# Rebuilding the norm and the state-space scan of a two-block network inside the first block's program

**Profile.** One profiled execution on the slowest core, in us unless ns is written; L12 is line 12 of the kernel. 1 busy time (PEld: TensorE's weight loads), 2 busy tenths in 40 slices (PEclk: granted clock), 3 DMA queues, 4 the chain that ended last, 5 costly groups with the idle time before them and its releaser, 6 DMA issues. The chain is left out here.

```text
span 1493.7 us, 20042 instructions; the slowest of 8 cores (1470.8 to 1493.7 us)
## 1 busy us (share of the span) xinstructions
PE 1274.0 (85%) x7822; PEld 1070.8 (72%) x7822; DVE 826.2 (55%) x1634; ACT 512.4 (34%) x1008; POOL 124.2 (8%) x162
## 2 busy tenths in 40 slices
PE   5799998999877899999977999702567999999998
PEld 4677765777765667777655877502556999999997
DVE  3667854345774788787855656483974222053220
ACT  5622334455442245454655322142011211112111
POOL 0000000000002000100000000062650000000000
PEclk8999989899998999999998999955777999999999
DMA  7465740314655012121034755329995888888884
GB/s 228 135 191 170 217 139 17 109 60 141 208 178 177 31 60 61 64 73 61 33 109 140 242 188 188 108 105 189 228 204 148 255 297 285 290 291 284 294 286 161
DMA packets 105659, 248.03 MB, mean 166 GB/s; under 512 B 17878, under 2 KB 50518, under 8 KB 104408
## 3 DMA queue, kind: packets, MB, share of 16 engines
q1 hardware_dynamic: 98108, 221.29, 49.5%
q0 software_dynamic: 7456, 25.45, 4.8%
HBM read 220.73 MB, written 25.97 MB: 165 GB/s over the span
## 5 line engine op out<-in xcount | busy, mean ns | idle before, releaser
L230 PE MATMUL half<-hH,wH 128*128 128x512 f32 x576 | 241.6, 419 | 17.5 <-ACTq L590 5.2
L230 PE MATMUL half<-hH,wL 128*128 128x512 f32 x576 | 230.2, 400 | 0.0
L230 PE MATMUL half<-hL,wH 128*128 128x512 f32 x576 | 230.1, 399 | 0.0
L2566 PE MATMUL tail_acc<-tail_h,tail_ring 128*128 128x131 f32 (+1 forms) x1792 | 202.0, 274 | 0.0
L2566 PEld LDWEIGHTS tail_acc<-tail_h,tail_ring 128*128 128x128 f32 x1792 | 201.5, 190 | 0.0
L230 PEld LDWEIGHTS half<-hH,wH 128*128 128x128 f32 x576 | 111.9, 194 | 47.0 <-issue 21.8
L230 PEld LDWEIGHTS half<-hH,wL 128*128 128x128 f32 x576 | 111.3, 193 | 25.1
L230 PEld LDWEIGHTS half<-hL,wH 128*128 128x128 f32 x576 | 112.0, 194 | 22.3 <-issue 1.2
L2528 DVE TENSOR_TENSOR tail_scaled<-tail_acc,tail_rstd 128x131 f32<-128x131 f32 (+3 forms) x112 | 32.9, 294 | 126.0 <-PE tail_acc L2566 125.3
L2566 PE MATMUL tail_acc<-tail_g,tail_ring 128*128 128x128 f32 (+1 forms) x832 | 96.4, 275 | 0.0
L2566 PEld LDWEIGHTS tail_acc<-tail_g,tail_ring 128*128 128x128 f32 x832 | 94.7, 191 | 0.0
(11 more groups left out here) (380 smaller groups left out, 2315.6 us busy)
## 6 DMA issues: line engine op xcount, KB each, us to landing
tail_ring<-in_w_ffn_in SPq DMA_DIRECT2D x88, 512.0 KB, 4.8
y_mlstm<-in_w_ada SPq DMA_DIRECT2D x42, 512.0 KB, 6.3
w_stage<-in_w_in SPq DMA_DIRECT2D x36, 512.0 KB, 5.0
tail_ring<-in_w_ffn_out SPq DMA_DIRECT2D x32, 512.0 KB, 5.3
y_mem<-in_w_ada SPq DMA_DIRECT2D x30, 512.0 KB, 5.3
out_w_ada<-in_w_ada SPq DMA_DIRECT2D x24, 512.0 KB, 4.6
tail_ring<-in_conv_w_in SPq DMA_DIRECT2D x24, 512.0 KB, 4.7
tail_ring<-in_ssm_w_out SPq DMA_DIRECT2D x16, 512.0 KB, 7.6
```

The source lines that it names most:

```text
L230: last = pe.matmul(bank(n, c0, c1), w[:, b, k * P:(k + 1) * P], s["rhs"](x, k)[:, c0:c1], start=(k == 0 and w is self.wH and x == 0), stop ...
L2566: last = pe.matmul(acc[t % NACC][:, s["c0"]:c1], ring[:, n % RING, j * P:(j + 1) * P], s["rhs"][:, k, s["c0"]:c1], start=(k == 0), stop=(k ...
```

**Starting point.**

| what | us |
|---|---|
| median of the runs shown | 1489.71 |
| the profiled execution, its own time | 1495.54 |
| its span, slowest core (core 6) | 1493.7 |
| spans of the 8 cores | 1470.8 to 1493.7 |
| PE busy | 1274.0 (85%) |
| DVE busy | 826.2 (55%) |
| ACT busy | 512.4 (34%) |
| POOL busy | 124.2 (8%) |
| last matmul of the output projection ends | 957.6 |
| first matmul of the tail starts | 1153.18 |

**Reference program.**

```
    x = x + y                       # end of the first block
return rmsnorm(x, final_g)
...
    h = modulate(rms_norm(x, norm1_g[i]), sh1, sc1)
    bu_re = jnp.einsum('blgh,gph->blgp', u, bbar_re)
    bu_im = jnp.einsum('blgh,gph->blgp', u, bbar_im)
    _, _, xr, xi = lax.associative_scan(_ssm_combine, (a_r, a_i, bu_re, bu_im), axis=1)
    y = (jnp.einsum('ghp,blgp->blgh', c_re.astype(f32), xr)
         - jnp.einsum('ghp,blgp->blgh', c_im.astype(f32), xi))
    y = y.reshape(bsz, seqlen, D_MODEL) + d.astype(f32) * h.astype(f32)
    y = jax.nn.gelu(y).astype(h.dtype)
```

**Patch.** The blocks `norms` and `scan` are gone. One function, `state_space`, is written into the first block's program, so no barrier lies between the projection, the norm and the scan.

- **Picking on PE.** ACT makes eight 128x128 matrices `apart`, the identity times `pick[c]` (L1247 in the new file). PE adds up the eight stretches in PSUM: of x in `select_x` (64 matmuls), of u in `select_u` (8 for each pass) and of the states in `select_states` (8 for each pass). POOL does no arithmetic any more.
- **No h for the own stretch.** The term d times h is put into the Toeplitz kernel as a diagonal, by 32 small matmuls in `ScanPrep`.
- **Layout in HBM.** `ScanPrep` also writes the finished Toeplitz tiles, by 64 DMAs on POOL from HBM to HBM, so that a pass loads them in one DMA. Tables of a pass are one DMA too; the row of decays is now made by ACT from `kept`.
- **Inputs pass by pass.** Each pass has its own buffers. U of a pass is loaded when the two tiles of `s_in` that it needs are stored. These stores are issued by POOL.
- **Outputs of two passes at a time.** Two passes write into four column tiles of the PE array (rows 0, 32, 64 and 96 of PSUM), then 8 transposes of 128x128 and three gelus serve four tiles of y.
- **ACT tables.** The Ln table is loaded before the last square, the gelu table after the own stretch's rstd.

```diff
-                                                 self.ca[:, part, q * NQ:q * NQ + P], start=(part == 0), stop=(part == 1))
+                                                 self.ca[:, part, q * NQ:q * NQ + P], start=(part == 0), stop=False)
+                            last = pe.matmul(o[0:2 * GROUP_W, 0:GROUP_W], self.env["ident"][:, q * 2 * GROUP_W:(q + 1) * 2 * GROUP_W],
+                                             self.d_apart[:, r % 2, :], start=False, stop=True)
...
+            c.ts(dve, self.d_apart[:, r % 2, :], self.same[:, :], self.env["c_"]("ssm_d_2", r), ALU.mult)
...
+            pool.wait_ge(self.k_out, 32 * (r + 1))
+            tz_d = part(env["tz_d"], r)[0].rearrange("p (g c) -> p g c", c=P)[:, 2 * q0:2 * (q0 + QPART), :]
+            kernel = k_d.rearrange("h q e c -> h (q e) c")[:, 2 * q0:2 * (q0 + QPART), :]
+            for n in range(STEP):
+                pool.dma_start(tz_d[n * GROUP_W:(n + 1) * GROUP_W], kernel[:, :, n * GROUP_W:n * GROUP_W + P]).then_inc(self.tz_out, 16)
...
-        sp.wait_ge(env["diff_gate"].mul, 2 * HEADS)
+        sp.wait_ge(stream.done, last_half)
...
+        for c in range(CORES):
+            act.activation(p.apart[:, c, :], env["ident"][:, :], ACT.Copy, scale=env["pick"][:, c:c + 1]).then_inc(p.picked, 1)
...
+        act.activation(p.idle[:, :], eps[:, 0:1], ACT.Ln)
+        square(KD - 1)
...
-        for m in range(KD - 2, KD):
-            add_square(m)
+        add_square(KD - 2)
+        select_x(pe, p, env, 0)
+        add_square(KD - 1)
...
+def select_x(pe, p, env, n):
+    banks = (env["halves"][0][:, :], env["halves"][1][:, :], env["four"][:, 0:BANK])
+    k0, k1 = X_BANKS[n]
+    pe.wait_ge(p.picked, CORES)
+    pe.wait_ge(p.added, 2 * KD if n == len(X_BANKS) - 1 else 2 * KD - 4 + n)
+    for k in range(k0, k1):
+        for c in (*range(1, CORES), 0):
+            h0 = 0 if c else HALO
+            o = (k - k0) * W
+            last = pe.matmul(banks[n][:, o + h0:o + W], p.apart[:, c, :], p.x1[:, k, c * OWN + h0 - HALO:(c + 1) * OWN],
+                             start=(c == 1), stop=(c == 0))
+    last.then_inc(p.selected, 1)
...
-    def turns(self, sp, r):
-        tables = self.env["tab_d"][r].rearrange("p i (q c) -> p i q c", c=TURNS)
-        sp.dma_start(self.tab[:, r % 2, :, :, :], tables[:, :, :, 0:NSTEP]).then_inc(self.landed["tab"][r % 2], 16)
-        sp.dma_start(self.turn_w[:, r % 2, :, :, :], tables[:, 0:2, :, NSTEP:]).then_inc(self.landed["tab"][r % 2], 16)
-
-    def outputs(self, sp, r):
-        sp.dma_start(self.ca[:, r % 2, :, :], self.env["ca_d"][r]).then_inc(self.landed["ca"][r % 2], 16)
-        kernel = self.env["k_d"][r].rearrange("h q e c -> h (q e) c")
-        for n in range(STEP):
-            sp.dma_start(self.Tz[n * GROUP_W:(n + 1) * GROUP_W, r % 2, :, :],
-                         kernel[:, :, n * GROUP_W:n * GROUP_W + P]).then_inc(self.landed["tz"][r % 2], 16)
...
-                for n, c in enumerate(range(HERE, CORES)):
-                    pool.wait_ge(rest, 1 + 2 * n)
-                    pool.tensor_tensor(x_part[:, :, :], x1[:, :, c * OWN - HALO:(c + 1) * OWN],
-                                       pick[:, c:c + 1].unsqueeze(2).to_broadcast([P, KD, W]), ALU.mult).then_inc(rest, 1)
-                    pool.wait_ge(rest, 2 + 2 * n)
-                    pool.tensor_tensor(x_rest[:, :, :], x_rest[:, :, :], x_part[:, :, :], ALU.add).then_inc(rest, 1)
...
-                    before = "clear"
-                    for c in range(CORES):
-                        i0 = 0 if c else 2
-                        c0 = c * OWN_C - 2 + i0
-                        dve.wait_ge(*W_.after(before, r))
-                        dve.scalar_tensor_tensor(out=st_w[:, :, :, i0:WC], in0=st[:, :, :, c0:c0 + WC - i0], scalar=pick[:, c:c + 1],
-                                                 in1=st_w[:, :, :, i0:WC], op0=ALU.mult, op1=ALU.add).then_inc(W_.sem, 1)
-                        before = f"st{c}"
...
+        def inputs(r):
+            h = env["h_d"].rearrange("(g h) n c -> n h g c", h=GROUP_W)[:, :, r * NG:(r + 1) * NG, :]
+            sp.wait_ge(h_stored[r], 16 * KT)
+            for n in range(STEP):
+                sp.dma_start(U[r][n * GROUP_W:(n + 1) * GROUP_W, :, :], h[STEP - 1 - n]).then_inc(in_landed[r], 16)
...
+        sp.wait_ge(p.w_lo, KD)
+        g(0)
+        sp.wait_ge(p.done, 2 * KD - 2)
+        g(1)
+        sp.wait_ge(env["modulation"].summed, env["modulation"].n)
+        tables(0)
+        sp.wait_ge(p.done, 2 * KD)
+        sp.wait_ge(turns.out, 16 * PREP_PARTS)
+        inputs(0)
+        tables(1)
+        inputs(1)
+        g(2)
+        inputs(2)
+        sp.wait_ge(p.summed, KD)
+        tables(2)
+        inputs(3)
+        sp.wait_ge(prep.tz_out, 16 * STEP * PREP_PARTS)
+        g(3)
+        sp.wait_ge(*NA.after("rstd_w"))
+        sp.wait_ge(x_scaled, KD)
+        tables(3)
+        outputs(0)
+        outputs(1)
+        sp.wait_ge(TU, 2)
+        outputs(2)
+        outputs(3)
+        sp.wait_ge(TV, PASSES)
...
+        for k in range(KD):
+            pool.wait_ge(*NA.after(f"shift{k}"))
+            pool.dma_start(env["h_d"][k * P:(k + 1) * P].rearrange("p n c -> p (n c)"), shifted[k // 4][:, k % 4, :]).then_inc(h_stored[k // KT], 16)
...
+        def select_states(r):
+            pe.wait_ge(*V.after("s_im", r))
+            if r:
+
+                pe.wait_ge(*B.after("m3", r - 1))
+            o = st_sum.rearrange("p (i q c) -> p i q c", i=2, c=WC)
+            for c in (*range(1, CORES), 0):
+                i0 = 0 if c else 2
+                c0 = c * OWN_C - 2 + i0
+                last = pe.matmul(o[:, :, :, i0:WC], apart[:, c, :], st[:, :, :, c0:c0 + WC - i0], start=(c == 1), stop=(c == 0))
+            last.then_inc(TS, 1)
...
+        def place(half, s, i):
+
+            r, g = 2 * half + s // KT, s % KT * KD + i
+            return r, g, accY[i // 4][s * SLOT:s * SLOT + WC, i % 4 * P:(i % 4 + 1) * P]
+
+        def from_u(half, s, i):
+            r, g, o = place(half, s, i)
+            pe.matmul(o, u_w[:, r, g, :], Tz[r][:, g, :], start=True, stop=False)
+
+        def from_states(half, s, i, part):
+            r, g, o = place(half, s, i)
+            return pe.matmul(o, z_w[:, r % 2, part, g // 2, g % 2, :], ca[r][:, part, g // 2 * NQ + GROUP_W:(g // 2 + 1) * NQ],
...
+        select_x(pe, p, env, 1)
+        select_x(pe, p, env, 2)
+        pe.wait_ge(*NA.after("x2"))
+        inputs(0)
+        select_u(0)
+        pe.wait_ge(*NA.after("square"))
+        for k in range(KD):
+            last = pe.matmul(total_w, ones[:, :], sq_w[:, k, :], start=(k == 0), stop=(k == KD - 1))
+        last.then_inc(own_total, 1)
+        inputs(1)
+        select_u(1)
+        pe.wait_ge(*NA.after("ln_w"))
+        select_states(0)
+        inputs(2)
+        select_u(2)
+        select_states(1)
+        inputs(3)
+        select_u(3)
+
+        select_states(2)
+        for half in range(2):
+            pe.wait_ge(out_landed[half], 16 * 4)
+            pe.wait_ge(AU, 2 * (half + 1))
+            if half:
+
+                pe.wait_ge(AG, 3)
+                select_states(3)
+            pe.wait_ge(*B.after("im1", 2 * half + 1))
+            for i in range(KD):
+                for s in range(SLOTS):
+                    from_u(half, s, i)
+                for part in range(2):
+                    for s in range(SLOTS):
+                        last = from_states(half, s, i, part)
+            last.then_inc(TY, 1)
+            turn_y(half)
...
+        for k in range(4):
+            shift(k)
+        take_x(0, accY[0])
+        shift(4)
+        shift(5)
+        take_x(1, accY[1])
+        shift(6)
+        shift(7)
+        take_x(2, env["four"])
+        act.wait_ge(*NA.after("x2"))
+        act.activation(sq_w[:, :, :], xw[:, :, :], ACT.Square).then_inc(NA.sem, 1)
+        decays(0)
+        decays(1)
+        take_u(0)
+        act.wait_ge(own_total, 1)
+        act.activation(rw[:, :], total_w, ACT.Ln, scale=1.0 / D, bias=eps[:, 0:1]).then_inc(NA.sem, 1)
+        act.wait_ge(*NA.after("ln_w"))
+        act.activation(rw[:, :], rw[:, :], ACT.Exp, scale=-0.5).then_inc(NA.sem, 1)
+        act.activation(p.idle[:, :], eps[:, 0:1], ACT.Gelu_apprx_tanh)
+        take_u(1)
+        decays(2)
+        take_u(2)
...
+        def back(r):
+
+            dve.wait_ge(TS, r + 1)
+            if r:
+                dve.wait_ge(*B.after("im1", r - 1))
+            if r + 1 < PASSES:
+
+                dve.wait_ge(*V.after("im", r + 1))
+            w = lambda x: x.rearrange("p (a c) -> p a c", a=PARTS)
+            for n, (s, c) in enumerate(((0, 0), (1, 1), (1, 0), (0, 1))):
+                dve.tensor_tensor(w(b_w[:, n, :]), w(st_sum[:, s * QPAIRS * WC:(s + 1) * QPAIRS * WC]), tab[r][:, :, c, TAB_ALL:TAB], ALU.mult).then_inc(B.sem, 1)
+            dve.wait_ge(*B.after("m3", r))
+            if r >= 2:
+
+                dve.wait_ge(TY, 1)
+            for i, op in enumerate((ALU.subtract, ALU.add)):
```

(16 more changed lines are left out.)

556 lines of the change are left out of this document (211 added, 345 removed).

**After the run.** Run time went down by 4.6%.

The changed kernel takes 1421.62 us (median), the kernel before 1489.76 in the same set: ratio 0.9543, 95% interval 0.9526 to 0.9561, 68 us or 4.6% less. Forecast were 1425 and a range from 1404 to 1450. The later kernels ran in three sets, each on one chip, and the granted clock wandered more there; ratios have intervals of ±0.004 to ±0.010, so beside them I give the **stretch**: the time from the start of the projection's last matmuls to the tail's first matmul, read from each core's timeline of PE and averaged over the eight cores. It is 195.7 us before and 123.0 after (119.9 to 125.2 on single cores). What follows it takes 337.5 to 339.2 us in the changed kernel and 337.6 to 340.5 before, so the gain lies in the stretch.

A forecast was written before the change was run, and what follows sets the result against it. The 195.6 us between projection and tail bound the kernel, as a chain over several engines. Tail start 1082.9 - 1153.2, plus 5.4 of preparation, gives -64.9: 1430.6 profiled, 5.8 lower as median, so 1425; range 1404 to 1450.

The forecast's parts named there:

- first inputs: Start of the scan's pass 0: U landed and PE's first input matmul at 990, inputs formed in 5.5 us by 995.5.
- DVE's chain: In the scan: DVE's rotations, scans and rotations back until the states of pass 2 stand, 42.0 us, to 1037.5.
- the first half: Output matmuls of passes 0 and 1: start at 1045 when their loads land, take 11.1 us, end at 1056.1.
- between the halves: After the first output half: 1.3 + 4.5 us to 1061.9, then PE's state pick 3.7 and DVE's rotation back 2.2.
- the second half: Output matmuls of the last two passes on PE: 11.1 us, ending at 1078.9.
- Join: From the projection's end into the norm: no drain between, `both` ready at 971.2 and not at 979.8.
- DMA's chain: Stores and loads after 976: 58 us, to 1034; then Toeplitz and ca of passes 0 and 1 land by 1045.
- Outputs: In the scan: 96 output matmuls a half on four column tiles, 0.116 us each, 11.1 us a half.
- the rival of full overlap: Output matmuls on four column tiles overlap fully: 12 us less, time 1413; chance 0.12.
- Last pick: PE's picking of the states after the last pass's scans, ahead of the second output half: 3.7 us.
- Preparation: `ScanPrep` ahead of the projection: 32 added matmuls cost PE 5.4 us; POOL needs 6.2 of a 16.25 us gap.
- the rival that made the kernel slower: POOL's new stores in the preparation hold back DVE; at 3.5 us for each small DMA, time 1535; chance 0.03.

**Why the prediction was right, and where it missed.**

Forecast were -64.9 us, measured -68.1 by the medians and 1495.54 - 1422.87 = -72.7 by the profiled executions. On their slowest cores the way from the projection's end to the tail took 122.3 us, forecast 125.3 (before 195.6). The 3.0 us between them are a sum of misses that nearly cancel: first inputs +7.6, their length and DVE's chain +0.2 each, no wait of the first half for its loads -3.6, the first half -5.7, between the halves +3.3 (the slow last pick), the second half -4.1, behind it -0.9. What was right is the path: join, U, DVE's chain, outputs. That its length came out within 3 us, with terms missed by up to 7.6, is luck.

- **Join: right.** `both` was ready at +13.8 us (forecast +13.6). The drain is off the path; the kernel with its own block gave back 7 to 10 us, more than the 6.7 I had for it, and not by the drain alone.
- **First inputs: mis-sized.** Forecast +32.4 for the first input matmul, measured +40.0 on core 2. Tile 1 was shifted 1.0 us later than forecast. Its store left 2.5 us after that (POOL's row at 982.05, idle 3.58), on every core; so it does in every kernel in which POOL issues the stores, but for the one with its own block and the one without POOL's 64 copies (0.3 us). What POOL waits for there stays open. From U's issue to the inputs it was 14.5 us for the 10.5 that I had, an issue of 3.77, a landing of 4.9 and 1.8 for the stores beside it. Without stores it still takes 11.3 on the mean, as U moves 1 MB at 121 GB/s, and the stores add 3.6.
- **DVE's chain: right.** From 1005.32 to the states of pass 2 at 1047.5 it is 42.2 us, and so it is on all eight cores; forecast 42.0.
- **DMA's chain: right in time, wrong in who waits.** Pass 3 waited for DVE and not for its loads, as forecast. Toeplitz and ca of passes 0 and 1 were to land at +87.4. They landed at +87.5 on core 2, and at +84 to +95 on the eight cores (+90 on the mean). U's first load left 3.6 us late, and the higher rates (222 and 360 GB/s in the windows above, for 149 and 306) made up for it. The first half was to wait for them. As the first inputs were 7.6 us late, DVE's chain came last on five cores, core 2 among them, and the first half began behind the pick at +91.7; on the other three (1, 5 and 7) it began within 0.1 us of the landing. So the two chains end close together: on core 2 only 4.2 us lay between them. Repacking Toeplitz carries this: without it the first half waits 7.0 us for its loads on the mean.
- **Outputs: the term that was mis-sized.** I took 0.116 us a matmul, 11.1 us a half, because the two records of a fp32 matmul wait for each other. Measured 5.43 and 7.04 on core 2, the second in part at the lower clock. With four tiles in rotation the other tiles fill that wait too: one, two and four tiles give 19.9, 10.25 and 5.43. This was the rival of full overlap, to which I gave 0.12; its mechanism was right, though its time of 1413 was not reached, as the first inputs were late. "TensorE: Matmul & The Clock Gate", in the Trainium skill's section on array tiling, reports 2.38 times for three tiles; here four gave 3.7 times (19.9 / 5.43); three were not run.
- **Last pick: mis-sized.** 6.48 us for 3.7, after 3.88 us of standing still, most of it at the lower of the two clock levels. I had priced PE's clock for the first inputs (5.5 us, measured 5.55) and not here.
- **Preparation: below the forecast as far as it can be read.** The projection began 2 us later on the mean of the cores (795.3 and 797.4), forecast 5.4; the cores of one kernel differ by more than that (792.1 to 804.6). POOL's slack was 10.02 us a part behind 8 issues of 0.53, where 16.25 less 6.2 was forecast: the rival that made the kernel slower never came near.

**What to carry to other kernels.**

When many small matmuls with few weight columns follow one another, spread them over all four column tiles in rotation; the gain here, in fp32 with 17 weight columns, was nearly in proportion to the tiles. A load that another engine's store must precede should be priced by its bytes at the rate of its row length, from a row in which it moves alone, and not by a landing time read in an idle stretch. Where PE waits ahead of a short burst, price that burst at the lower clock. When two chains end close together, as DVE's and the loads' did here, say which one a miss elsewhere would bring in front.
